# Softmax ahead of key selection on VectorE, a GpSimd wait per attention round, and v scaled on ScalarE

**Profiler page.** How to read it: one execution, slowest core, us unless ns; L and a number is a source line. 1 busy time by engine, 2 the same in 40 slices (tenths; PEclk the granted TensorE clock), 3 DMA queues, 4 the chain that set the end, 5 groups by cost and what they waited for, 6 DMA issues and landing times.

```text
span 1878.0 us, 23904 instructions
## 1 busy us (share of the span) xinstructions
PE 1799.1 (96%) x8412; PEld 1431.5 (76%) x8412; DVE 1031.5 (55%) x1893; ACT 913.2 (49%) x1558; POOL 641.8 (34%) x359
## 2 busy tenths in 40 slices
PE   5999998999999999999999999999998999999997
PEld 4777766788887776677888888887776788888885
DVE  4455535899998488843555554123335555555212
ACT  5555553788887334344544444222446544444321
POOL 3222233121121132332444444444442344444442
PEclk9999998999999999989999999999999999999998
DMA  7332323899998222221333323333332223323331
GB/s 277 133 128 67 137 67 125 328 385 385 388 378 308 71 84 67 80 79 57 95 97 101 98 93 96 97 99 107 124 106 63 68 91 100 100 91 98 93 104 65
DMA packets 70407, 259.55 MB, mean 138 GB/s; under 512 B 13595, under 2 KB 16795, under 8 KB 57896
## 3 DMA queue, kind: packets, MB, share of 16 engines
q1 hardware_dynamic: 65672, 250.97, 39.2%
q0 software_dynamic: 4640, 7.32, 1.0%
HBM read 247.52 MB, written 18.43 MB: 142 GB/s over the span
## 4 chain that ended last, share of the span: by engine, by line
PE 57%; DVE 3%; ACT 2%; issue 2%; POOL 1%; SPq 0%; DMA 0%; DVEq 0%; POOLq 0%; ACTq 0%
PE ps L207 17%; PE ps L209 17%; PE ps L208 17%; ACT prob L654 2%; PE ps L530 1%; PE ps L543 1%; PE ps L553 1%; DVE selb L1170 1%; DVE m L1169 1%; DVE prob L726 1%; POOL ring_wl L274 0%; DVE prob L711 0%; PE ps L576 0%; PE ps L1045 0%; DVE fo L2642 0%
## 5 line engine op out<-in xcount | busy, mean ns | idle before, releaser
L274 POOL TENSOR_TENSOR ring_wl<-ring_w,ring_wh 128x1024 fp32r<-128x1024 f32 (+1 forms) x229 | 544.6, 2380 | 929.2 <-ACT ring_wh L266 929.1
L207 PE MATMUL ps<-two_x_high,ring_wh 128*128 128x512 f32 x1064 | 421.2, 396 | 0.0
L209 PE MATMUL ps<-two_x_high,ring_wl 128*128 128x512 f32 x1064 | 415.2, 390 | 0.0
L208 PE MATMUL ps<-two_x_low,ring_wh 128*128 128x512 f32 x1064 | 415.1, 390 | 0.0
L266 ACT CAST ring_wh<-ring_w 128x1024 fp32r<-128x1024 f32 (+1 forms) x229 | 235.3, 1030 | 205.3 <-PE ps L209 204.6
L207 PEld LDWEIGHTS ps<-two_x_high,ring_wh 128*128 128x128 f32 x1064 | 200.2, 188 | 49.0 <-issue 7.1
L209 PEld LDWEIGHTS ps<-two_x_high,ring_wl 128*128 128x128 f32 x1064 | 200.3, 188 | 42.4
L208 PEld LDWEIGHTS ps<-two_x_low,ring_wh 128*128 128x128 f32 x1064 | 200.4, 188 | 41.7 <-issue 1.2
L926 ACT ACTIVATE acc<-ps,param 128x512 f32<-128x512 f32 x88 | 68.6, 779 | 172.0 <-DVE ps L946 172.0
L207 PE MATMUL ps<-hid_high,ring_wh 128*128 128x512 f32 x352 | 136.9, 389 | 0.0
L208 PE MATMUL ps<-hid_low,ring_wh 128*128 128x512 f32 x352 | 136.9, 389 | 0.0
(11 more groups left out here) (322 smaller groups left out, 3184.4 us busy)
## 6 DMA issues: line engine op xcount, KB each, us to landing
ring_w<-in_w_ff_up SPq DMA_DIRECT2D x88, 512.0 KB, 3.7
one_wg<-in_w_gate SPq DMA_DIRECT2D x32, 1024.0 KB, 8.1
one_wu<-in_w_up SPq DMA_DIRECT2D x32, 1024.0 KB, 8.3
one_wd<-in_w_down SPq DMA_DIRECT2D x32, 1024.0 KB, 8.8
ring_w<-in_w_ff_down SPq DMA_DIRECT2D x32, 448.0 KB, 3.3
ring_w<-in_w_da SPq DMA_DIRECT2D x24, 512.0 KB, 3.7
ring_w<-in_w_ff_down SPq DMA_DIRECT2D x16, 512.0 KB, 3.5
ring_w<-in_w_rel SPq DMA_DIRECT2D x12, 512.0 KB, 3.8
```

What stands on the lines that cost most here:

```text
L207: mm(out, wh, xh, start=start, stop=False)
L208: mm(out, wh, xl, start=False, stop=False)
L209: return mm(out, wl, xh, start=False, stop=stop)
L274: self.c.nc.gpsimd.tensor_tensor(self.low[s][:, 0:k, :], self.slab[s][:, 0:k, :], self.high[s][:, 0:k, :].bitcast(F32), ALU.subtract).then ...
```

**Old kernel.**

| what | value |
|---|---|
| median time (3 runs, 1878.02 to 1882.58) | 1878.74 us |
| profiled execution: own time / span | 1879.88 / 1878.0 us |
| granted TensorE clock, mean of the span | 0.988 |
| TensorE busy | 1799.1 us (96%) |
| VectorE busy | 1031.5 us (55%) |
| ScalarE busy | 913.2 us (49%) |
| GpSimd busy | 641.8 us (34%) |
| one weight split on GpSimd (L274), mean | 2380 ns |

**Task.**

```python
def dsa_sparse_attention(q, k, v, q_idx, k_idx, w_idx):
    topk = min(IDX_TOPK_MAX, seq // 4)                       # 128
    ...
        rel = jax.nn.relu(jnp.einsum('bqhd,bsd->bqhs', qib, k_idx))
        score = jnp.einsum('bqhs,bqh->bqs', rel, wib)
        score = jnp.where(admissible[None], score, NEG)
        _, idx = lax.top_k(score, topk)
        ...
        p = jax.nn.softmax(logits, axis=-1)
        return jnp.einsum('bhqk,bqkhd->bqhd', p, v_sel)

def chunked_relpos_attention(q, k, v, rel_bias):
    ...
        logits = jnp.einsum('bqhd,bshd->bhqs', qc, kc) * scale + bias[None]
        p = jax.nn.softmax(jnp.where(valid, logits, NEG), axis=-1)
        return jnp.einsum('bhqs,bshd->bqhd', p, vc)
```

**Patch.** VectorE's order in a round changes. One selection pair of tile 2 now stands between the first half of the shift and the first half of the normalising. Behind the softmax come four pairs of tile 1, and three pairs of tile 2 behind k. The pairs of tile 3 (512 keys) stand behind these, no longer at the end of the round but ahead of the low part of the attention's output, and are dealt out to the four rounds as 5, 5, 4 and 2 instead of 4 each. A tile is marked as soon as its sixteen pairs are done. In a rotated round q's rotation moves ahead of the second selection place, k's stays behind it. GpSimd waits at the start of each round's splits until all eight tiles of the round's attention are normalised. The scaling of v by its norm moves from one VectorE instruction to four ScalarE activations, behind the high part of the attention's output.

```diff
+TAKE = [((2,), (1,) * 4, (2,) * 3 + (3,) * n) for n in (5, 5, 4)] + [((2,), (1,) * 4 + (2,) * 3, (3, 3))]
@@ Pairs.gpsimd
             for i in self.parts(r):
+                if i == 0:
+                    emit_wait(pool, self.normed, 8 * r)
                 if i == 2:
                     mask(r)
@@ Pairs.scalar, at the end of a round
+            if kv:
+                act.wait_ge(self.v_turned, r + 1)
+                if r == 0:
+                    act.wait_ge(self.norms.col_ok, self.nth + 1)
+                for j in range(TT):
+                    ins = nc.scalar.activation(buf["v"][:, j, :], c.ps[:, 6, P * j:P * j + P], ACT.Identity,
+                                               bias=c.zero[:, 0:1], scale=self.norms.col[:, j:j + 1])
+                ins.then_inc(self.v_ok, 1)
@@ Pairs.vector
                     shift(r, ka, ORDER[4:], 4)
+                if self.select and r < 5:
+                    self.select.top_keys(dve, r - 1, 0)
                 normalise(r, ka, ORDER[:4], 0)
...
+            if rope:
+                rotated(r, 0)
             if self.select and 0 < r < 5:
-                self.select.top_keys(dve, r - 1, 0)
+                self.select.top_keys(dve, r - 1, 1)
             if go and not rope:
                 direct(r, 1)
             if r == 0 and after_k:
                 after_k(dve)
-            if rope:
-                rotated(r, 0)
-                if kv:
-                    rotated(r, 1)
+            if rope and kv:
+                rotated(r, 1)
             if self.select and 0 < r < 5:
-                self.select.top_keys(dve, r - 1, 1)
-            if kv:
-                dve.wait_ge(self.v_turned, r + 1)
-                emit_wait(dve, self.pv_done, r)
-                if r == 0:
-                    dve.wait_ge(self.norms.col_ok, self.nth + 1)
-                nc.vector.tensor_tensor(v[:, :, :], c.bank(6).rearrange("p (a e) -> p a e", a=TT),
-                                        col[:, :].unsqueeze(2).broadcast_to([P, TT, P]), ALU.mult)\
-                  .then_inc(self.v_ok, 1)
+                self.select.top_keys(dve, r - 1, 2)
             if attend:
                 dve.wait_ge(self.o_high, r)
                 ...
-            if self.select and 0 < r < 5:
-                self.select.top_keys(dve, r - 1, 2)
@@ Select.top_keys
-        qt = part + 1
-        x = selb[:, OFF[qt]:OFF[qt] + P * (qt + 1)]
-        for _ in range(share):
+        for qt in TAKE[r][part]:
+            x = selb[:, OFF[qt]:OFF[qt] + P * (qt + 1)]
             then(nc.vector.max(m8[:, :], x))
             then(nc.vector.match_replace(x, m8[:, :], x, TAKEN))
-        if r == 3:
+            before.append(qt)
+            if before.count(qt) == TOPK // 8:
                 # marking of the tile's taken keys, as before
```

More of the change, by code:

```diff
@@ L700, in scalar @@
                 nc.scalar.copy(buf["o_high"][:, self.chunk(r - 1), :], c.bank(7)).then_inc(self.o_high, 1)
+            if kv:
[6 more added lines that the diff above has]
+                ins.then_inc(self.v_ok, 1)
     def vector(self, dve, after_q=None, after_k=None, last=None):
-        c, nc, ring, buf, rs, col = self.c, self.c.nc, self.ring, self.buf, self.norms.rs, self.norms.col
+        c, nc, ring, buf, rs = self.c, self.c.nc, self.ring, self.buf, self.norms.rs
         nmax, total, inv, esink, sink_u = (buf[n] for n in ("nmax", "total", "inv", "esink", "sink_u"))
-        qT, kT, v, tmp, tmp2 = (buf[n] for n in ("qT", "kT", "v", "tmp", "tmp2"))
+        qT, kT, tmp, tmp2 = (buf[n] for n in ("qT", "kT", "tmp", "tmp2"))
         def shift(r, kind, tiles, at):
@@ L1157, in top_keys @@
         m8, selb = buf["m8"], buf["selb"]
-        share = TOPK // 8 // 4
-        n = [2 * share * (3 * r + part)]
+        before = [qt for parts in TAKE[:r] for some in parts for qt in some] + [
+            qt for some in TAKE[r][:part] for qt in some]
+        n = [2 * len(before)]
         def then(ins):
@@ L1164, in then @@
             dve.wait_ge(self.taken, n[0])
-        qt = part + 1
-        x = selb[:, OFF[qt]:OFF[qt] + P * (qt + 1)]
-        for _ in range(share):
+        for qt in TAKE[r][part]:
+            x = selb[:, OFF[qt]:OFF[qt] + P * (qt + 1)]
             then(nc.vector.max(m8[:, :], x))
             then(nc.vector.match_replace(x, m8[:, :], x, TAKEN))
-        if r == 3:
[L1172 to L1175, removed]
+            before.append(qt)
+            if before.count(qt) == TOPK // 8:
+                nc.vector.tensor_scalar(x, x, 0.5 * TAKEN, NEG, ALU.is_gt, ALU.mult).then_inc(self.marked, 1)
+                dve.wait_ge(self.marked, 2 * qt - 1)
+                d = x[:, -P:]
+                nc.vector.tensor_tensor(d, d, self.c.k("cmask"), ALU.add).then_inc(self.marked, 1)
 class Gate:
```

**Predicted.** VectorE, not TensorE, was taken to bound the relative-position rounds; their stretch would take 98.7 + 0.9 + 3.5 = 103.1 us against 115.1, saving 12.0 us: 1866.7 us, range 1862.5 to 1871.0.

**Effect.** About level: a run takes 0.3% less time than it did.

The changed kernel takes 1873.67 us (median of 10 runs, 1872.51 to 1875.55), the kernel before 1878.64 us (10 runs, 1877.55 to 1882.58): a ratio of 0.997, 95% interval 0.9962 to 0.9978, so 4.1 to 7.1 us faster. The profiled execution took 1872.51 us, with a span of 1870.6 us and a mean granted clock of 0.990.

What follows compares the result with a forecast made beforehand.

Steps and rivals of the forecast that it cites:

- the fourth round's wait, "3.5 late": Last relative-position round: q, seven selection pairs and two markings precede k, ready 28 us after the round's start, 3.5 us late.
- its way to the other side: GpSimd's later splits and swaps hold k past 800 us, TensorE idles, then runs at lowered clock: 1882 us; slower, chance 0.02.

**Why the prediction was right in its direction and too large in size.**

The prediction was 1866.7 us, 12.0 us of gain; measured were 5.0 us by the medians and 7.4 us by the traces on which it rested.

**What bounds: right.** It said that VectorE, not TensorE, sets the rounds with relative-position attention, since key selection over 512 keys stood between one round and the next shift. With the new order three of the four rounds that selection prolongs fell from 27.11 us to 25.22, 25.19 and 24.65 us, 6.3 us together; forecast were 0.4 us over TensorE's 24.67 in the first two and nothing in the third. With the order alone, GpSimd's wait and ScalarE's scaling of v taken back, the kernel took 1873.59 us against 1873.67. So the order is the main cause of the gain. ScalarE's scaling saves VectorE 0.6 us in each of two rounds, 1.2 of the 6.3 us, by the trace; that GpSimd's wait costs nothing fits, though it was only taken out together with the scaling.

**The step that failed: the fourth round's wait, "3.5 late".** The prediction gave the last round before the first DSA scores 28.2 us (24.67 + 3.5, since k would come 3.5 us after TensorE asks for it); it took 32.23. Two terms were wrong.

The first is VectorE's addition that completes q's rotation, for which the prediction named no price of its own and no neighbour on GpSimd; it takes 0.69 us everywhere in the kernel before. Put where the change puts it, it starts 0.15 us after a GpSimd weight split and takes 2.81 us. So k is ready 5.0 us, not 3.5, after TensorE asks for it; without the 2.1 us more the wait would have been 2.9 us, 0.6 under the forecast. With that split held until q was done the addition took 0.69 us again. The trace of the kernel before had a warning: a marking of selected keys that began 0.40 us behind a split took 2.15 us there, and a larger one without a split beside it 0.36. The Trainium skill, on the page "SBUF — State Buffer", section "Who interferes with whom", says that a VectorE instruction with two SBUF inputs and a GpSimd instruction that reads SBUF exclude each other, and that whichever starts second waits for the whole of the first; a VectorE instruction with one SBUF input, outside the two-port modes, does not meet GpSimd. By that rule q's addition, whose inputs are both in SBUF, is blocked by a split that began before it, and a `max` of key selection, with one input, is not. The trace agrees: the addition ended 0.55 us after the split, and a `max` over 256 keys that began at 778.63 us, inside GpSimd's multiply (777.83 to 779.11), took its usual 0.43 us.

The second is the clock. The prediction put a lowered clock only into its way to the other side. It comes with the new stall too: the granted clock fell to 0.56 of full speed for the 5 us from 785 us on, and the part of the round that takes 7.39 us at full clock took 9.94, 2.55 us more. The kernel before had paid for its own, longer stall in the same way, 3.6 us behind 5.5; that loss was counted as gone, and 2.55 us of it were not.

With both collisions and the stall removed together (the k split held behind q, and k's rotation moved ahead of the selection over 384 keys) TensorE went into the first DSA round without a stall, the additions for q and k took 0.69 us, the clock stayed at full speed, the round took 27.04 us instead of 32.23, and the kernel 1869.92 us. One of the two edits alone gave 1871.67 us (k earlier) and 1871.07 us (split later): in each a stall was left (2.3 and 3.7 us), the clock still fell, and a new pair of VectorE and GpSimd instructions met.

**The sum.** For the stretch from the value transposes of the first round with relative-position attention to those of the first DSA round the prediction was 103.1 us; measured were 107.3. Of the 4.2 us, 1.45 are the longer stall, 2.55 the clock and 0.15 the first three rounds. So the main cause of the outcome is this: the order won 6.3 us in three rounds, and in the fourth a new wait for k with the low clock behind it, 7.5 us, took back all but about 1.5 of the 9.1 us that the removed wait for the shift, with its own low clock, had cost over TensorE's pace. The rest of the miss, between the 7.4 us of the traces and the 5.0 us of the medians, no run located for certain. What is seen is that the traced execution of the kernel before took 1.2 us more than its median and that of the changed kernel 1.2 us less, and that the time to the second block, which the change does not touch, varies by 3.8 us over the traces of this case.

**The range** was 1862.5 to 1871.0 us, so it counted on the fourth round at near its forecast.

**What to carry to other kernels.**

When work is reordered on an engine, ask of each moved instruction what the neighbouring engine runs at its new time: here 2.1 us of a 5 us stall came from one addition that had been moved beside a GpSimd instruction, and each single edit against the stall produced another collision. A stall that is shortened but not removed can keep a part of the price of TensorE's slow restart (here 2.55 us behind a stall of 5.0 us and 1.6 behind one of 3.7): price what follows it at either clock, and count the restart as won only when the stall is gone. Where one engine feeds two chains at the end of a phase (here selection for the bias, rotation for k), the last round needs its own order; the order that suits the rounds before it does not carry over.

**What the runs showed of the hardware that was not expected.**

An addition on VectorE with both inputs in SBUF took 0.69 us alone, 2.81 us started 0.15 us behind a GpSimd split, and 2.39 us started 0.5 us behind one. A marking of 128 x 256 values, an instruction with a single input, was held as well: it took 0.29 us alone, 1.23 us beside a GpSimd multiply and 2.15 us beside a split. The selection's `max` and `match_replace` over 256 keys, with one input too, kept their 0.4 us beside a split, so the number of inputs alone did not tell which instruction was held.

TensorE's granted clock fell at idle stretches of 5.0 us (mean of the 5 us from 785 us on: 0.56), 3.7 us (0.75) and 2.3 us (0.66), and stayed at 1.00 at one of 0.65 us. At the longest of them it fell while TensorE still idled; at that of 2.3 us it was still 1.00 when work began again at 784.05 us, and 0.50 from 786 to 788. In the kernel before it lay at 0.50, the lower level of 1.2 GHz, from 800 to 805 us, at an idle stretch of 5.5 us (796.3 to 801.8).
